# Exchanging the halves of the rotary embedding with four scaled 32-row copies on ScalarE instead of a permutation product on TensorE

## The chip, the cores and the metric

The kernel runs on one core of a Trainium2 chip. The metric is the device time of one execution, in microseconds (us). Three runs of the kernel before took 2546.53, 2548.67 and 2551.98 us; the median is 2548.67 us. The engines are named as the profile names them: PE is TensorE's matrix product and PEld its weight load, DVE is VectorE, ACT is ScalarE, POOL is GpSimd, SP is the engine whose queue loads the weights.

## The reference

One inference step of a two-layer decoder trunk for 1024 prompt tokens and 8 sample tokens of width 1024, all in float32. Layer 0 is gated linear attention beside cross-attention into 256 memory tokens, then a SwiGLU network. Layer 1 is windowed attention with three dilations over shared keys and values, beside the same kind of memory attention, then a SwiGLU network. What the change touches are the queries (12 heads) and the shared keys (4 heads) of layer 1, which are normed per head of 64 and rotated:

```
def rope(x, pos):                       # half = 32
    x1, x2 = xf[..., :half], xf[..., half:]
    return concatenate([x1 * cos - x2 * sin, x2 * cos + x1 * sin], axis=-1)

qd = rope(rms_norm(qd.reshape(Bn, T, 12, 64), b_g_q), pos)
k  = rope(rms_norm(k.reshape(Bn, T, 4, 64), g_k), pos)
```

The norm's gain is a number per channel, and the norm's root is a number per token and head, so both can be multiplied in before or after the rotation.

## The kernel before

Activations lie with channels on the 128 partitions and the 1032 tokens along the row. A tile holds 128 channels, that is two heads, and a row is handled in three chunks of 344 tokens (`CH`). Every product of a weight tile with a chunk is done as three products of split numbers (lines 666 to 668) for each of eight blocks of 128 channels: 24 matmuls into one PSUM bank. Each engine works through its own instructions in program order and waits on semaphores for the others.

The change lies in the projections of layer 1. The loop over `STEPS_B` has 36 steps n = 0 to 35 (12 tiles by 3 chunks). Step n makes one tile and chunk in bank n % 3. Of the first 30 steps, 24 are key or query tiles and get the rotary embedding (`ROPE_B`: n = 2, 5 and 8 to 29); the other six are queries of the memory attention. Each engine runs the same loop, a step behind one another:

- PE at step n: the 24 matmuls (`step_product`), then `head_sum` for the step before (line 692: a product with ones that adds squares over each head, into bank 6; it waits until DVE has applied the norm of the step before that, since bank 6 holds its root), then the exchange of halves for the step before (line 1113: a product of `turn_in` with the permutation matrix `swap`, into bank 7), then a part of the memory attention.
- ACT at step n: `kept(n)`, which waits for the product and for a rotary step writes the bank, times the gain, to `turn_in` (line 1738) and the squares to `hsq` (line 1364); then the logarithm and exponential that make the root for step n-1 (lines 1323, 1325); then its part of the memory attention.
- DVE at step n: bank times gain times cosine (line 2310, after `hsq`), then for step n-1 the exchanged rows times sine in bank 7 (line 2318), the sum (line 2321) and the multiplication by the root (line 2330, or 2327 for tiles stored in turned order), then its part of the memory attention.

The memory attention takes a block of 128 tokens every third step. At n = 6, 9, ..., 27 PE makes its scores (line 732), DVE their maxima (lines 1917 and 1920) and ACT the four exponentials (line 1412, which stand ahead of `kept(n+1)` in ACT's order). At n+1 DVE inverts the sums and scales the probabilities (lines 1926 and 1932). At n+2 PE transposes them (line 740, which waits for line 1932) and ACT copies them out (line 1421). At n+4 PE makes the outputs (line 752).

Of the kernel before, what the change touches and what calls it, by code (L numbers as in the profile page):

```python
# [22 lines left out]
ACT = mybir.ActivationFunctionType  # L23
ALU = mybir.AluOpType
# [7 lines left out]
CH = T // 3  # L32
# [38 lines left out]
def chunk(c):  # L71
    return slice(c * CH, (c + 1) * CH)
# [76 lines left out]
def trunk_program(nc, x_d, mem_d, w_d, cst_d, lvl_d, tri_d, gain_d, gate2_d, rope_d, state_d,  # L149
# [3 lines left out]
    with ctx:  # L153
# [23 lines left out]
        swap = cst[:, 384:512]  # L177
        smp_col = cst[:, 512:520]
        smp_head = cst[:, 520:776].rearrange("p (t m) -> p t m", t=2)
        gain = at("gain", [P, NG], O_C + 4128)  # L180
# [3 lines left out]
        turn_in = at("turn_in", [P, 2, CH], O_C + 15360)  # L184
# [45 lines left out]
        rope = at("rope", [P, 2, T], O_L + 8 * ROW)  # L230
# [59 lines left out]
        banks = [bank(i) for i in range(8)]  # L290
# [15 lines left out]
        s_ev = sem("evacuated")  # L306
# [21 lines left out]
        s_rope, s_rsw, s_rc, s_rs_ = (sem("rope_" + n) for n in ("landed", "swapped", "cos", "sin_and_sum"))  # L328
# [63 lines left out]
        ROPE_B = [i for i, (t, c) in enumerate(STEPS_B[:NB_NORM]) if t not in B_M]  # L392
# [21 lines left out]
        EV_KV = 8 + 3 * NA_IN  # L414
# [242 lines left out]
        def _(pe):  # L657
# [124 lines left out]
            for n, (t, c) in enumerate(STEPS_A):  # L782
# [4 lines left out]
                if n in MEM_TURN:  # L787

                    i = MEM_TURN.index(n)
# [305 lines left out]
            for n, (t, c) in enumerate(STEPS_B):  # L1095
                if n < 3:
                    pe.wait_ge(s_down, 24 * JFF - 5 + n)
                if n - 3 in ROPE_B:
                    pe.wait_ge(s_rc, ropes_before(n - 2))
                step_product(U_KV, EV_KV, NORM_KV, n, t, c)  # L1100
                if n == 0:
                    pe.wait_ge(s_down, 24 * JFF - 2)
                    norm_sum(NORM_KV + 1, HK, CH)
                if n == 2:
                    norm_sum(NORM_KV + 2, HK, CH)
                if 1 <= n <= NB_NORM:
                    head_sum(HN_B + n - 1, CH)
                if n - 1 in ROPE_B:
                    i = ROPE_B.index(n - 1)
                    pe.wait_ge(s_ev, EV_KV + n)  # L1110
                    if i:
                        pe.wait_ge(s_rs_, 2 * i)
                    pe.matmul(banks[7][:, 0:CH], swap, turn_in[:, i % 2], start=True, stop=True).then_inc(s_rsw, 1)
                mem_attention(1, mq_b, n)
                if n in SMP_PE:
                    pe.wait_ge(s_hn, rope_done(-1))
                    mem_samples(1, SMP_PE.index(n))
# [100 lines left out]
            i = 0  # L1218
# [95 lines left out]
        def _(act):  # L1314
# [415 lines left out]
            def kept(n):  # L1730

                t, c = STEPS_B[n]
                tile_ready(act, MM_KV, U_KV, t, c)
                if n in ROPE_B:
                    i, g = ROPE_B.index(n), HEAD_B[n][1]
                    if i >= 2:
                        act.wait_ge(s_rsw, i - 1)
                    nc.scalar.activation(turn_in[:, i % 2], banks[n % 3][:, 0:CH], ACT.Copy, scale=gain[:, g:g + 1]).then_inc(s_ev, 1)
                    head_square(HN_B + n, banks[n % 3][:, 0:CH])
                else:  # L1740
                    nc.scalar.activation(place_b(t, c), banks[n % 3][:, 0:CH], ACT.Copy).then_inc(s_ev, 1)
                    if n < NB_NORM:
                        act.wait_ge(s_ev, EV_KV + n + 1)
                        head_square(HN_B + n, HEAD_B[n][0])
# [102 lines left out]
        def _(dve):  # L1847
# [447 lines left out]
            for n in range(3 * NB_IN):  # L2295
# [16 lines left out]
                if n - 1 in ROPE_B:  # L2312
# [1 line left out]
                    x, g, c = HEAD_B[n - 1]  # L2314
                    i = ROPE_B.index(n - 1)
                    turned, root = banks[7][:, 0:CH], banks[6][:, 0:CH]
                    dve.wait_ge(s_rsw, i + 1)
                    nc.vector.tensor_tensor(turned, turned, rope[:, 1, chunk(c)], ALU.mult).then_inc(s_rs_, 1)
                    dve.wait_ge(s_rc, i + 1)
                    dve.wait_ge(s_rs_, 2 * i + 1)  # L2320
                    nc.vector.tensor_tensor(x, x, turned, ALU.add).then_inc(s_rs_, 1)
# [75 lines left out]
            i = 0  # L2397
# [200 lines left out]
```

## Time and profile before

| what | value |
|---|---|
| median of three runs | 2548.67 us |
| span of the profiled execution, first to last instruction | 2545.9 us |
| PE busy | 2475.8 us (97%) |
| DVE busy | 1042.9 us (41%) |
| ACT busy | 518.2 us (20%) |
| POOL busy | 908.2 us (36%) |
| mean granted clock of TensorE | 0.988 of full speed |
| share of PE in the chain that ended last | 90% |

The span is the time between the first and the last instruction of one profiled execution; the time of a run is taken around it. The busy share says how much of the span an engine had an instruction in flight. The granted clock has two levels here, 1.00 (2.4 GHz) and 0.50 (1.2 GHz), and a number between them is a mean over a stretch. The projections of layer 1 lie at about 1390 to 1592 us of the span.

### The profile page before, as it was taken

Reading aid. Unit: us, or ns where it says so; the run is one execution under the profiler, and the core shown is the slowest. Engines: PE = TensorE matmul, PEld = TensorE weight load, DVE = VectorE, ACT = ScalarE, POOL = GpSimd, SP = SyncE. Lnnn points to the kernel's source line nnn. Section 1 sums busy time; section 2 is a strip of 40 time slices with the busy share of each in tenths; the row PEclk is TensorE's granted clock in tenths of the full one; section 3 lists DMA queues with packets and bytes.
Section 4 is the critical chain, followed back from the end, with each engine's and each line's share of the span. In section 5 each row is a group of like instructions: output and inputs, shape, how many; then the busy total and the mean of one; then the engine's idle time right before and its main releaser. Section 6 shows DMA issues by size and latency. Waiting matters only on the chain.

```text
span 2545.9 us, 40380 instructions
## 1 busy us (share of the span) xinstructions
PE 2475.8 (97%) x16301; PEld 2374.8 (93%) x16301; DVE 1042.9 (41%) x1651; ACT 518.2 (20%) x1118; POOL 908.2 (36%) x449
## 2 busy tenths in 40 slices
PE   7999998899999999999999999999999999999999
PEld 6899987789999999999999888679999999999999
DVE  5321228844533333333336454515533333333333
ACT  5432235532100000000003443123200000000000
POOL 4322335333344433433334331301433433334332
PEclk9999999999999999999999999999999999999999
DMA  6111132141111111111111401410111111111112
GB/s 214 45 42 34 50 125 65 54 148 42 42 50 49 49 41 49 42 49 49 41 50 51 157 26 56 142 67 9 57 44 50 41 49 49 42 49 41 49 41 75
DMA packets 41170, 154.53 MB, mean 61 GB/s; under 512 B 4832, under 2 KB 11616, under 8 KB 38896
## 3 DMA queue, kind: packets, MB, share of 16 engines
q1 hardware_dynamic: 33456, 116.49, 14.0%
q10 hardware_dynamic: 7616, 36.63, 3.8%
q8 instruction: 75, 1.23, 0.2%
q14 instruction: 23, 0.19, 0.0%
HBM read 134.77 MB, written 18.33 MB: 60 GB/s over the span
## 4 chain that ended last, share of the span: by engine, by line
PE 90%; DVE 5%; ACT 2%; issue 2%; DMA 1%; DVEq 0%; ACTq 0%; SPq 0%
PE bank L666 26%; PE bank L668 26%; PE bank L667 26%; PE bank L864 1%; PE bank L1291 1%; PE bank L1152 1%; PE bank L1264 1%; PE bank L692 1%; PE bank L1261 1%; PE bank L732 1%; DVE x_lo L1876 1%; PE bank L685 1%; PE bank L752 1%; PE bank L1286 1%; PE bank L740 1%
## 5 line engine op out<-in xcount | busy, mean ns | idle before, releaser
L666 PE MATMUL bank<-x_hi,w_hi 128*128 128x344 f32 (+1 forms) x3272 | 1060.3, 324 | 12.8 <-DVE x_lo L1900 5.5
L668 PE MATMUL bank<-x_hi,w_lo 128*128 128x344 f32 (+1 forms) x3272 | 1045.8, 320 | 0.0
L667 PE MATMUL bank<-x_lo,w_hi 128*128 128x344 f32 (+1 forms) x3272 | 1045.7, 320 | 0.0
L548 POOL TENSOR_TENSOR w_hi<-w_raw,zero 128x1024 fp32r<-128x1024 f32 x176 | 340.1, 1932 | 1435.8 <-PE bank L668 1396.7
L666 PEld LDWEIGHTS bank<-x_hi,w_hi 128*128 128x128 f32 x3272 | 618.0, 189 | 27.0 <-issue 23.2
L667 PEld LDWEIGHTS bank<-x_lo,w_hi 128*128 128x128 f32 x3272 | 617.8, 189 | 2.1 <-issue 0.5
L668 PEld LDWEIGHTS bank<-x_hi,w_lo 128*128 128x128 f32 x3272 | 618.0, 189 | 0.0
L550 POOL TENSOR_TENSOR w_lo<-w_raw,w_hi 128x1024 fp32r<-128x1024 f32 x176 | 433.4, 2463 | 13.8
L2220 DVE TENSOR_TENSOR hid<-sil,bank 128x344 f32<-128x344 f32 x132 | 67.5, 512 | 775.5 <-PE bank L668 740.5
L666 PE MATMUL bank<-hid_hi,w_hi 128*128 128x344 f32 x1056 | 340.1, 322 | 1.2 <-issue 1.2
L667 PE MATMUL bank<-hid_lo,w_hi 128*128 128x344 f32 x1056 | 337.6, 320 | 0.0
L668 PE MATMUL bank<-hid_hi,w_lo 128*128 128x344 f32 x1056 | 337.5, 320 | 0.0
L2235 DVE TENSOR_TENSOR h<-h,bank 128x344 f32<-128x344 f32 x528 | 256.7, 508 | 150.6 <-PE bank L668 150.6
L1698 ACT ACTIVATE sil<-bank 128x344 f32<-128x344 f32 x132 | 60.2, 458 | 855.7 <-PE bank L668 855.7
L2224 DVE TENSOR_TENSOR hid_lo<-hid,hid_hi 128x344 fp32r<-128x344 f32 x132 | 214.1, 1645 | 7.9 <-ACT hid_hi L1705 7.6
L666 PEld LDWEIGHTS bank<-hid_hi,w_hi 128*128 128x128 f32 x1056 | 198.5, 188 | 2.7 <-issue 1.4
L668 PEld LDWEIGHTS bank<-hid_hi,w_lo 128*128 128x128 f32 x1056 | 199.0, 188 | 0.0
L667 PEld LDWEIGHTS bank<-hid_lo,w_hi 128*128 128x128 f32 x1056 | 198.2, 188 | 0.1
L1705 ACT ACTIVATE hid_hi<-hid 128x344 fp32r<-128x344 f32 x132 | 64.7, 492 | 443.5 <-DVE hid L2220 443.5
L864 PE MATMUL bank<-dqk 128*128 128x128 f32 x448 | 64.6, 305 | 17.7 <-DVE s_acc L2054 8.6
L864 PEld LDWEIGHTS bank<-dqk 128*128 128x128 f32 x448 | 60.3, 216 | 22.4 <-DVE s_acc L2054 11.1
L576 POOL TENSOR_TENSOR dec<-b_cum 128x512 f32<-128x512 f32 x28 | 32.3, 1153 | 88.1 <-DVE b_cum L1952 35.8
(310 smaller groups left out, 1769.1 us busy)
## 6 DMA issues: line engine op xcount, KB each, us to landing
w_raw<-in_w SPq DMA_DIRECT2D x187, 512.0 KB, 3.4
h<-in_x SPq DMA_DIRECT2D x3, 1376.0 KB, 8.0
h_spill<-h ACTq DMA_DIRECT2D x1, 4128.0 KB, 11.8
h<-h_spill ACTq DMA_DIRECT2D x1, 4128.0 KB, 13.7
g_spill<-ring ACTq DMA_DIRECT2D x6, 516.0 KB, 2.7
h<-in_x ACTq DMA_DIRECT2D x1, 3096.0 KB, 9.9
st_ring<-in_state SPq DMA_DIRECT2D x4, 768.0 KB, 4.4
out_sstate<-st_ring SPq DMA_DIRECT2D x4, 768.0 KB, 3.3
```

The source lines that it names most:

```text
L548: nc.gpsimd.tensor_tensor(w_hi[:, s], w_raw[:, s], zero[:].broadcast_to([P, 1024]), ALU.add).then_inc(s_whi, 1)
L550: nc.gpsimd.tensor_tensor(w_lo[:, s], w_raw[:, s], w_hi[:, s].bitcast(F32), ALU.subtract).then_inc(s_wlo, 1)
L576: nc.gpsimd.tensor_tensor(dlo, ref, lo_, ALU.subtract)
L666: pe.matmul(out, wh, xh, start=(i == 0), stop=False)
L667: pe.matmul(out, wh, xl, start=False, stop=False)
L668: mm = pe.matmul(out, wl, xh, start=False, stop=(i == n - 1))
L864: mm = pe.matmul(out, decayed_of(n)[:, cols], decayed_of(n)[:, cols], start=True, stop=True)
L1698: nc.scalar.activation(sil[:, c], banks[c][:, 0:CH], ACT.Silu).then_inc(s_sil, 1)
L1705: nc.scalar.activation(hid_hi[:, f, chunk(c)], hid[:, c], ACT.Copy).then_inc(s_hhi, 1)
L2220: nc.vector.tensor_tensor(hid[:, c], sil[:, c], banks[3 + c][:, 0:CH], ALU.mult).then_inc(s_hid, 1)
L2224: nc.vector.tensor_tensor(hid_lo[:, f, chunk(c)], hid[:, c], hid_hi[:, f, chunk(c)].bitcast(F32), ALU.subtract).then_inc(s_hlo, 1)
L2235: nc.vector.tensor_tensor(h[:, m, chunk(c)], h[:, m, chunk(c)], banks[n % 6][:, 0:CH], ALU.add).then_inc(s_down, 1)
```

## The change

The product with `swap` goes. ACT now writes the exchanged rows itself: four activations, each of which reads 32 partitions of the bank and writes them, times their gain, to the other half of the same head in `turn_in`. The gain is taken from the rows that are read. DVE's multiplication by the sine reads `turn_in` instead of bank 7 and still writes bank 7. ACT's wait for a free `turn_in` buffer is now on DVE's multiplication by the sine (`s_rs_`) and no longer on the product (`s_rsw`); DVE's wait on the product becomes a wait on the last copy (`s_ev`).

```
                 if 1 <= n <= NB_NORM:
                     head_sum(HN_B + n - 1, CH)
-                if n - 1 in ROPE_B:
-                    i = ROPE_B.index(n - 1)
-                    pe.wait_ge(s_ev, EV_KV + n)
-                    if i:
-                        pe.wait_ge(s_rs_, 2 * i)
-                    pe.matmul(banks[7][:, 0:CH], swap, turn_in[:, i % 2], start=True, stop=True).then_inc(s_rsw, 1)
                 mem_attention(1, mq_b, n)
...
                     if i >= 2:
-                        act.wait_ge(s_rsw, i - 1)
-                    nc.scalar.activation(turn_in[:, i % 2], banks[n % 3][:, 0:CH], ACT.Copy, scale=gain[:, g:g + 1]).then_inc(s_ev, 1)
+                        act.wait_ge(s_rs_, 2 * (i - 2) + 1)
+                    for q in range(4):
+                        rows, into = slice(32 * q, 32 * q + 32), slice(32 * (q ^ 1), 32 * (q ^ 1) + 32)
+                        op = nc.scalar.activation(turn_in[into, i % 2], banks[n % 3][rows, 0:CH], ACT.Copy, scale=gain[rows, g:g + 1])
+                    op.then_inc(s_ev, 1)
                     head_square(HN_B + n, banks[n % 3][:, 0:CH])
...
-                    dve.wait_ge(s_rsw, i + 1)
-                    nc.vector.tensor_tensor(turned, turned, rope[:, 1, chunk(c)], ALU.mult).then_inc(s_rs_, 1)
+                    dve.wait_ge(s_ev, EV_KV + n)
+                    nc.vector.tensor_tensor(turned, turn_in[:, i % 2], rope[:, 1, chunk(c)], ALU.mult).then_inc(s_rs_, 1)
```

ScalarE's order before, from `kept(n)` of a step that also has scores of the memory attention to the root made in the next step:

```order
L1738 ACTIVATE turn_in<-bank,gain 128x344
L1364 ACTIVATE hsq<-bank 128x344
L1323 ACTIVATE bank<-bank 128x344
L1325 ACTIVATE bank<-bank 128x344
L1412 ACTIVATE bank,mem_st<-bank,mem_st 128x256 x4
L1738 ACTIVATE turn_in<-bank,gain 128x344
L1364 ACTIVATE hsq<-bank 128x344
L1323 ACTIVATE bank<-bank 128x344
L1325 ACTIVATE bank<-bank 128x344
```

The same place on ScalarE in the changed kernel, whose lines are numbered a few lower:

```order
L1734 ACTIVATE turn_in<-bank,gain 32x344 x4
L1358 ACTIVATE hsq<-bank 128x344
L1317 ACTIVATE bank<-bank 128x344
L1319 ACTIVATE bank<-bank 128x344
L1406 ACTIVATE bank,mem_st<-bank,mem_st 128x256 x4
L1734 ACTIVATE turn_in<-bank,gain 32x344 x4
L1358 ACTIVATE hsq<-bank 128x344
L1317 ACTIVATE bank<-bank 128x344
L1319 ACTIVATE bank<-bank 128x344
```

One copy of 128 rows has become four of 32 rows, ahead of the squares; nothing else moved. On TensorE the end of the same step, with the scores behind it, is this in the kernel before:

```order
L667 MATMUL bank<-x_lo,w_hi 128x344
L668 MATMUL bank<-x_hi,w_lo 128x344
L692 MATMUL bank<-hsq,cst 128x344
L1113 MATMUL bank<-turn_in,cst 128x344
L732 MATMUL bank<-mk_t,mq_b 128x256 x4
L666 MATMUL bank<-x_hi,w_hi 128x344
```

And in the changed kernel:

```order
L667 MATMUL bank<-x_lo,w_hi 128x344
L668 MATMUL bank<-x_hi,w_lo 128x344
L692 MATMUL bank<-hsq,cst 128x344
L732 MATMUL bank<-mk_t,mq_b 128x256 x4
L666 MATMUL bank<-x_hi,w_hi 128x344
```

The product of line 1113 is gone there and in the 23 other rotary steps; the rest of TensorE's order, and the order of DVE, POOL and SP, is as it was.

## Rows read from the trace of the kernel before

**Rows 1.** Windows, steps 9 to 29: us, busy us by engine, granted clock, DMA.

```profile
core 0: us, PE busy (x) PEld busy (x) DVE busy (x) ACT busy (x) POOL busy (x), PEclk, DMA share, GB/s
1441.05:1568.12 127.07, 127.07 (x814) 110.60 (x813) 69.32 (x144) 55.76 (x154) 38.56 (x19) 1.00 0.10 30
```

**Rows 2.** Timeline of PE, steps 15 to 18: start, us, engine, line, operation.

```profile
1477.51 0.74 PE L692 MATMUL bank<-hsq,cst 128*128 128x344 f32 x2
...
1483.70 0.74 PE L692 MATMUL bank<-hsq,cst 128*128 128x344 f32 x2
...
1489.86 0.74 PE L692 MATMUL bank<-hsq,cst 128*128 128x344 f32 x2
1490.43 0.74 PE L1113 MATMUL bank<-turn_in,cst 128*128 128x344 f32 x2
1491.01 1.04 PE L740 MATMUL bank<-cst,pr_b 128*128 128x128 f32 x8
...
1495.66 0.74 PE L692 MATMUL bank<-hsq,cst 128*128 128x344 f32 x2
```

**Rows 3.** Timeline of ACT, steps 15 and 16.

```profile
1477.71 0.55 ACT L1738 ACTIVATE turn_in<-bank,gain 128x344 f32<-128x344 f32 x1 [2.69 <-PE bank L668]
1478.16 0.45 ACT L1364 ACTIVATE hsq<-bank 128x344 f32<-128x344 f32 x1
1478.49 0.46 ACT L1323 ACTIVATE bank<-bank 128x344 f32<-128x344 f32 x1
...
1482.32 0.45 ACT L1412 ACTIVATE bank<-bank,mem_st 128x256 f32<-128x256 f32 x1 [2.89 <-DVE mem_st L1920]
...
1484.13 0.56 ACT L1738 ACTIVATE turn_in<-bank,gain 128x344 f32<-128x344 f32 x1
1484.56 0.47 ACT L1364 ACTIVATE hsq<-bank 128x344 f32<-128x344 f32 x1
```

**Rows 4.** Timeline of DVE, steps 15 and 16.

```profile
1478.64 0.58 DVE L2310 SCALAR_TENSOR_TENSOR q_b<-bank,gain,rope 128x344 f32<-128x344 f32 x1 [3.57 <-ACT hsq L1364]
...
1480.37 0.51 DVE L2330 TENSOR_TENSOR q_b<-q_b,bank 128x344 f32<-128x344 f32 x1
1480.79 1.28 DVE L1917 TENSOR_REDUCE mem_st<-bank 128x2 f32<-128x512 f32 x2
1482.11 0.17 DVE L1920 TENSOR_SCALAR mem_st<-mem_st 128x4 f32<-128x4 f32 x1
1485.07 0.58 DVE L2310 SCALAR_TENSOR_TENSOR q_b<-bank,gain,rope 128x344 f32<-128x344 f32 x1 [2.79 <-ACT hsq L1364]
...
1486.79 0.51 DVE L2330 TENSOR_TENSOR q_b<-q_b,bank 128x344 f32<-128x344 f32 x1
1487.22 0.17 DVE L1926 RECIPROCAL mem_st<-mem_st 128x4 f32<-128x4 f32 x1
1487.43 1.29 DVE L1932 TENSOR_TENSOR pr_b<-bank,mem_st 128x512 f32<-128x512 f32 x2
```

**Rows 5.** Timeline of ACT at 373 us: two activations in a row.

```profile
373.22 0.99 ACT L1446 ACTIVATE ring<-bank,gain 128x344 f32<-128x344 f32 x2 [5.51 <-DMA g_spill<-ring]
```

**Rows 6.** Instructions of line 1486 by form: duration ns min/median/max.

```profile
L1486 ACT ACTIVATE ring<-bank x36: 457/458/460, 215.9 to 362.3; 128x344 f32<-128x344 f32 x36
...
L1486 ACT ACTIVATE glr<-bank x3: 430/435/447, 67.0 to 97.1; 16x344 f32<-16x344 f32 x3
```

**Rows 7.** Timelines at 1416 us: a root applied on DVE, and `head_sum` behind it.

```profile
1415.97 0.51 DVE L2330 TENSOR_TENSOR k_b<-k_b,bank 128x344 f32<-128x344 f32 x1
...
1416.63 0.82 PE L692 MATMUL bank<-hsq,cst 128*128 128x344 f32 x2 [0.93 <-DVE k_b L2330]
```

**Rows 8.** Timeline of PE at three of its waits.

```profile
272.26 0.63 PE L805 MATMUL bank<-cst,ring 128*128 128x128 f32 x4 [1.40 <-DVE vs_a L1983]
...
1389.37 2.55 PE L685 MATMUL bank<-sq,cst 128*128 128x344 f32 x8 [0.59 <-DVE sq L1859]
...
1402.15 4.27 PE L685 MATMUL bank<-sq,cst 128*128 128x344 f32 x8 [2.10 <-DVE sq L1859]
```

**Rows 9.** Windows of PE behind two of these waits: granted clock third from last.

```profile
273.00:277.00 4.00, 4.00 (x29) 1.00 0.33 126
...
1402.00:1405.00 3.00, 2.85 (x5) 0.56 0.01 6
```

## The prediction

> **What bounds the kernel now.** I read the page's busy shares first: PE is busy for 97% of the span and holds 90% of the chain that ended last, so an edit counts by what it does to PE's row of work. Then the stretch that the change touches. From step 9 to step 29 PE is busy for all of the 127.07 us, at the full clock of 1.00, while ACT is busy for 55.76 and DVE for 69.32 us [rows 1]. PE never waits there, so each product taken away is worth its full length, as long as ACT and DVE keep up. They have room in their totals; whether they have it in their order is the question.
>
> PE's timeline shows a pattern of three steps, tied to the memory attention: `head_sum` starts at 1477.51, 1483.70, 1489.86 and again at 1495.66, that is after 6.19, 6.16 and 5.80 us, 18.15 us for the three [rows 2]. The stretch of rows 1 is seven such rounds (7 x 18.15 = 127.05).
>
> **What goes.** The exchange product runs from 1490.43 to the next instruction at 1491.01, 0.58 us [rows 2]. There are 24 of them. The one in step 3 gives nothing: PE then waits for DVE in step 4 anyway, for 0.93 us [rows 7], longer than 0.58. The ones in steps 6 and 30 lie in stretches where PE is late, and give 0.58 each. The other 21 lie in the seven rounds, where a round that PE alone bounds would shrink to 18.15 - 3 x 0.58 = 16.41 us.
>
> **What comes.** Each rotary step has four copies on ACT instead of one, ahead of the squares. I need c, the time from the start of one copy to the start of the next. The old copy of 128 rows took 0.55 us and the squares began 0.45 us after it [rows 3]. Two activations of the same width that also take an operand per partition last 0.99 us together; with 0.55 for the last, the second began 0.44 us after the first [rows 5]. Fewer rows hardly help: a plain copy of 16 rows by 344 took 435 ns against 458 for 128 rows [rows 6]. So c is 0.44. Its bounds are 0.33, the distance from the squares to the next activation [rows 3], and 0.55, copies that don't overlap at all.
>
> The Trainium skill (ScalarE: Activation LUTs, What ACT_TABLE_LOAD costs) gives an activation with one pointer operand 280 ns plus 0.833 ns per column, and an overlap of 93 ns: by it c would be 0.280 + 0.287 - 0.093 = 0.47, an estimate. The trace's 0.44 for this form is shorter and I keep it; with the page's figure the forecast would be about 1.4 us later.
>
> The three extra copies cost ACT 3 x 0.44 = 1.32 us a step, 27.7 us in the 21 steps. That fits beside 55.76 busy us in 127. But they stand in a row of dependences that closes on PE, which I now follow through one round. Zero is the `head_sum` of a step with scores (1477.51), and each distance is read off the start times [rows 3, 4]:
>
> - the first copy starts 0.20 later; four copies take 4c; from the squares to DVE's cosine product 0.48; on to the root's multiplication (line 2330) 1.73; on to the maxima 0.42, to line 1920 1.32, to ACT's first exponential 0.21; from there to `kept` of the next step 1.81, since the exponentials stand ahead of it;
> - again 4c; squares to cosine 0.51; to the root's multiplication 1.72; to the inversion 0.43, to the scaling of the probabilities 0.21, which lasts 1.29;
> - then PE may transpose: DVE's end at 1416.48 and PE's start at 1416.63 give 0.15 for the signal [rows 7]; from the transposes to the `head_sum` that ends the round 4.65 (1491.01 to 1495.66 [rows 2]).
>
> The sum without the copies is 15.13 us. With one copy in each place (2 x 0.44) it is 16.01, under the 18.15 that PE takes: this chain has 2.1 us of air today, and no wait shows. With four it is 15.13 + 8 x 0.44 = 18.65. A `head_sum` that had to wait lasted 0.82 us against 0.74 for the others [rows 7, 2], so I add 0.08: 18.73 us. PE alone would need 16.41. The new chain sets the round, and the round is 0.58 us longer than before, not 1.74 shorter.
>
> PE waits twice in it. Its `head_sum` two steps on would be free at 6.19 + 6.16 - 1.16 = 11.19, but needs the root applied: 0.20 + 4c + 0.48 + 1.73 + 0.42 + 1.32 + 0.21 + 1.81 + 4c + 0.51 + 1.72, plus 0.51 for the multiplication and 0.15 for the signal, is 12.58. It waits 1.4 us. After its 0.58 the transposes could start at 13.2 and get their operand at 15.13 - 4.65 + 3.52 = 14.0: a second wait of 0.8 us.
>
> Other queues: behind the copies on ACT stand the squares and the root of the step before. The root is ready at about 3.3, and DVE asks for it at 4.2, so it stays covered. ACT's new wait, on DVE's multiplication by the sine of two rotary steps ago, is met by the time `kept` starts (DVE does that multiplication 0.5 us after the cosine product of the step before); in the third step it is met at 11.3 and ACT is free to start at 11.4, nearly a tie, and off the chain. The sine product reads SBUF instead of PSUM: line 2330 with its bank operand and line 2318 last 0.51 alike, so I count zero; if it cost or gave 0.05, a round would move by 0.1.
>
> Sum: 7 x 0.58 = +4.1, less 2 x 0.58 = 1.2, is +2.9 us before the clock is looked at. Seven rounds at c = 0.33 give 6 x 0.11 = 0.66 less each, -1.7 in all; at c = 0.55, +7.5.
>
> **The clock.** PE's waits are now 2.2 us within 2.8. In the trace a wait of 2.10 us was followed by a granted clock of 0.56 in the next 3 us (2.4 to 1.2 GHz), and the eight products there took 4.27 us where the same eight took 2.55 at full clock: 1.7 us lost [rows 8, 9]. A single wait of 1.40 left the clock at 1.00 [rows 8, 9]. The new pair lies between these cases, nearer to the first, so I expect the clock to fall in some rounds and not in others. I take four of the seven: 4 x 1.7 = 6.9 us. In all 2.9 + 6.9 = +9.8 us.
>
> The sum is made against the profiled execution, whose span is 2545.9; the median of the runs lies 2.8 us above it. I add the difference to the median: 2548.7 + 9.8 = 2558.5 us.
>
> **The rivals.**
>
> - Chain as worked out, clock never falls: +2.9, 2551.6 us. For it: the two waits are parted by a product, and neither alone reaches 2.10. Against it: together they exceed it.
> - Clock falls in every round: 2.9 + 7 x 1.7 = +14.8, 2563.5 us. For it: each round has the same pair of waits.
> - Cheaper copies (the other side): four copies of 32 rows cost little more than one of 128, because they use different rows. Even at the bound of 0.33 the result is -1.7 (2547.0 us), no measurable change. Faster by more than 0.2% needs rounds under 17.6 us, that is 15.21 + 2 x 0.44 + 6c < 17.6, c under 0.25. At c = 0.20 the rounds take 17.29 and the total is 7 x -0.86 - 1.2 = -7.2, 2541.5 us. Against it stands the copy of 16 rows at 435 ns [rows 6].
> - PE stays the bound, because a link that I read as dependence is not one: 23 x 0.58 = -13.3, 2535.4 us. For it speaks only the low busy time of ACT and DVE [rows 1]; against it, each link is a wait in the code or the order of one engine.
>
> **How the numbers follow.** Chances: forecast, with the clock falling in two to six rounds, 0.43; chain with at most one fall 0.24; falls in all rounds, or copies near 0.55 together with falls, 0.15; copies near 0.33 without falls 0.06; copies under 0.25, 0.08; PE still the bound 0.04. A measurement of this kernel tells a change of about 0.2%, 5.1 us, from none. Slower than that are the first and third case and 0.03 of the second, where a little more than 2.9 us comes with the one fall: 0.61. Faster are the two last: 0.12. Between are the rest of the second and the copies at 0.33: 0.21 + 0.06 = 0.27. The range 2546 to 2566 holds the forecast, both clock cases and the copies at 0.33, and leaves out the two fast cases and a slow tail. The likeliest case alone spans 2555 to 2562.
>
> **What would show it.** Right: 96 copies of about 0.54 us in place of 24; in the rounds, PE idle before `head_sum` two steps after the scores (released by line 2327 or its twin for turned tiles), about 1.4 us, seven times; PE idle before the transposes, released by the scaling of the probabilities, about 0.8 us; `head_sum` to `head_sum` over three steps 18.7 us, and 20.4 where the granted clock drops below 1.00; the first exponential 6.1 us after the `head_sum` of its step instead of 4.8. Wrong: no waits of PE in the stretch and rounds near 16.4 us; or copies that start 0.2 us apart; or rounds of 18.7 with the clock at 1.00 throughout, which would leave only the 2.9 us.

## The result and the profile after

The changed kernel takes 2578.72 us (median of 4 runs, 2574.59 to 2579.94), beside 2548.96 for four runs of the kernel before. The recorded ratio is 1.0124, interval 1.0104 to 1.0143; here and below it is not the plain quotient of the two medians (1.0117), and the difference lies within the intervals. It is slower by 29.8 us, where 9.8 were forecast and the range ended at 2566. The direction was right; the size was three times too small.

The page of the changed kernel (busy time and share of each engine, the granted clock in tenths, the shares of the chain that ended last):

```profile
span 2578.1 us, 40333 instructions
PE 2479.2 (96%) x16253; PEld 2377.2 (92%) x16253; DVE 1054.2 (41%) x1651; ACT 560.7 (22%) x1190; POOL 909.4 (35%) x449
PEclk9999999999999999999999998989999999999999
PE 86%; DVE 7%; ACT 4%; issue 2%; DMA 1%; DVEq 0%; ACTq 0%; SPq 0%
```

PE's share of the chain fell from 90% to 86%. The windows of the seven rounds, and of one of them (us, busy us of PE, PEld, DVE, ACT, POOL, granted clock, DMA share, GB/s), answer to [rows 1]:

```profile
1441.57:1601.08 159.51, 131.44 (x772) 113.50 (x771) 80.33 (x146) 93.16 (x217) 39.40 (x19) 0.89 0.07 24
...
1487.42:1509.36 21.94, 18.11 (x112) 15.51 (x111) 11.16 (x19) 13.34 (x31) 6.25 (x3) 0.92 0.07 25
```

The stretch grew from 127.07 to 159.51 us, +32.4, and the span from 2545.9 to 2578.1, +32.2: all of the loss lies here. The rounds took 22.64, 23.21, 21.94, 22.99, 23.44, 23.84 and 21.45 us. PE, which never waited, is now idle for 28 of the 159.5 us, and its clock is 0.89 on the mean. DVE is busy for 80.33 us where it was busy for 69.32, although it has nearly the same instructions (146 and 144 in the two windows); that the forecast had not foreseen at all.

PE's timeline through the third round (start, us) answers to [rows 2]:

```profile
1487.42 0.74 PE L692 MATMUL bank<-hsq,cst 128*128 128x344 f32 x2
...
1493.03 0.74 PE L692 MATMUL bank<-hsq,cst 128*128 128x344 f32 x2
...
1502.60 1.49 PE L692 MATMUL bank<-hsq,cst 128*128 128x344 f32 x2 [3.83 <-DVE q_b L2327]
1503.92 1.85 PE L740 MATMUL bank<-cst,pr_b 128*128 128x128 f32 x8
...
1509.36 0.74 PE L692 MATMUL bank<-hsq,cst 128*128 128x344 f32 x2
```

The `head_sum` two steps on, at 1502.60, waits 3.83 us and not 1.4, and then runs at half the clock (1.49 us instead of 0.74). In some rounds `head_sum` still runs at the full clock (0.82 us at 1524.80) and the transposes behind it do not (1.97 us instead of 1.04). ACT's timeline in the same round, against [rows 3]:

```profile
1487.61 2.20 ACT L1734 ACTIVATE turn_in<-bank,gain 32x344 f32<-32x344 f32 x4 [3.81 <-PE bank L668]
1489.84 0.46 ACT L1358 ACTIVATE hsq<-bank 128x344 f32<-128x344 f32 x1
...
1494.01 0.45 ACT L1406 ACTIVATE bank<-bank,mem_st 128x256 f32<-128x256 f32 x1 [2.89 <-DVE mem_st L1917]
...
1495.73 0.21 ACT L1406 ACTIVATION_READ_ACCUMULATOR bank<-bank,mem_st 128x1 f32 x1
1495.97 0.54 ACT L1734 ACTIVATE turn_in<-bank,gain 32x344 f32<-32x344 f32 x1
...
1498.19 0.46 ACT L1358 ACTIVATE hsq<-bank 128x344 f32<-128x344 f32 x1
```

DVE's, against [rows 4], and POOL's at the same time:

```profile
1490.33 0.58 DVE L2307 SCALAR_TENSOR_TENSOR q_b<-bank,gain,rope 128x344 f32<-128x344 f32 x1 [6.65 <-ACT hsq L1358]
1490.82 0.52 DVE L2315 TENSOR_TENSOR bank<-turn_in,rope 128x344 f32<-128x344 f32 x1
...
1492.06 0.51 DVE L2327 TENSOR_TENSOR q_b<-q_b,bank 128x344 f32<-128x344 f32 x1
...
1498.68 0.58 DVE L2307 SCALAR_TENSOR_TENSOR q_b<-bank,gain,rope 128x344 f32<-128x344 f32 x1 [4.71 <-ACT hsq L1358]
1499.17 2.05 DVE L2315 TENSOR_TENSOR bank<-turn_in,rope 128x344 f32<-128x344 f32 x1
...
1501.94 0.51 DVE L2327 TENSOR_TENSOR q_b<-q_b,bank 128x344 f32<-128x344 f32 x1
```

```profile
1498.94 1.89 POOL L548 TENSOR_TENSOR w_hi<-w_raw,zero 128x1024 fp32r<-128x1024 f32 x1 [16.88 <-PE bank L668]
1500.92 2.50 POOL L550 TENSOR_TENSOR w_lo<-w_raw,w_hi 128x1024 fp32r<-128x1024 f32 x1
```

Two things are to be seen. Four copies and the start of the squares lie 2.23 us apart (1487.61 to 1489.84), 0.557 a copy, where 0.44 was taken. And the sine product of the second step takes 2.05 us where the one eight us earlier took 0.52: it starts 0.23 us after a product of POOL and ends 0.39 after it. All instructions of the two lines (minimum, median and maximum in ns) say the same:

```profile
L1734 ACT ACTIVATE turn_in<-bank,gain x96: 538/540/542, 1400.9 to 1594.0; 32x344 f32<-32x344 f32 x96
...
L2315 DVE TENSOR_TENSOR bank<-turn_in,rope x24: 510/614/2048, 1415.5 to 1597.8; 128x344 f32<-128x344 f32 x24
```

PE's waits from 1385 to 1620 (total, times, longest):

```profile
PE bank L692 <- DVE q_b L2324: 15.4, 4, 4.4
PE bank L692 <- DVE q_b L2327: 7.7, 2, 3.8
PE bank L692 <- DVE k_b L2327: 5.3, 2, 3.8
```

Eight waits before `head_sum`; seven are those of the rounds (3.83 three times, 4.08 twice, 4.44, 2.79).

The chain from 1487.42 to the waiting `head_sum`, link by link, beside the distances of the prediction:

| link | forecast | after |
|---|---|---|
| `head_sum` to the first copy | 0.20 | 0.19 |
| four copies, to the squares | 1.76 | 2.23 |
| squares, cosine, root applied, maxima, line 1917, exponential | 0.48+1.73+0.42+1.32+0.21 | 0.49+1.73+0.43+1.31+0.21 |
| exponentials, to the copies | 1.81 | 1.96 |
| four copies, to the squares | 1.76 | 2.22 |
| squares to cosine | 0.51 | 0.49 |
| cosine to root applied, with the sine product between | 1.72 | 3.26 |
| root applied to `head_sum` | 0.66 | 0.66 |
| sum | 12.58 | 15.18 |

The links that nothing touched agree within 0.02 us. Three terms are off: the copies by 0.93, the step from the exponentials to the copies by 0.15, the sine product by 1.54. From there to the end of the round it is 6.76 us instead of the 6.15 that the forecast's sum leaves (18.73 - 12.58); in this stretch the granted clock is low.

### The profile page after: what moved, and what is told of

Same layout as the page of the kernel before. It is cut to its first block, busy times and chain, and to the rows that moved or that the text cites. A ratio compares the mean times of both kernels' runs of the same rounds, so it can differ in the third digit from the quotient of the medians.

```text
span 2578.1 us, 40333 instructions
## 1 busy us (share of the span) xinstructions
PE 2479.2 (96%) x16253; PEld 2377.2 (92%) x16253; DVE 1054.2 (41%) x1651; ACT 560.7 (22%) x1190; POOL 909.4 (35%) x449
## 4 chain that ended last, share of the span: by engine, by line
PE 86%; DVE 7%; ACT 4%; issue 2%; DMA 1%; DVEq 0%; ACTq 0%; SPq 0%
PE bank L666 25%; PE bank L668 25%; PE bank L667 25%; PE bank L864 1%; ACT turn_in L1734 1%; PE bank L1285 1%; PE bank L1146 1%; PE bank L1258 1%; PE bank L740 1%; PE bank L1255 1%; DVE x_lo L1873 1%; PE bank L685 1%; DVE bank L2315 1%; PE bank L1280 1%; PE bank L692 1%
```

## The experiments

The theory after the comparison: the chain of the prediction sets the rounds, and three things lengthen it beyond the forecast: copies that do not overlap, the sine product held by POOL, and a clock that falls in every round. The rivals are that the crossing of rows makes a copy dear; that four activations load ACT too much wherever they stand; that the low clock costs little by itself. All kernels are edits of the changed kernel.

**Sine product from bank 7.** What it reads from PSUM is not the exchanged rows, so the rotary values differ.

```
-  nc.vector.tensor_tensor(turned, turn_in[:, i % 2], rope[:, 1, chunk(c)], ALU.mult)
+  nc.vector.tensor_tensor(turned, turned, rope[:, 1, chunk(c)], ALU.mult)
```

> The changed kernel, but DVE multiplies what stands in bank 7 by the sine instead of turn_in (so the exchanged rows are left out of the result; the four copies are still made and waited for). Theory: the sine product has two SBUF operands in the changed kernel and is held while POOL splits or scales a weight (2.05 us instead of 0.51 in the second step of most rounds). With one operand in PSUM it takes 0.51 everywhere, PE's wait before head_sum shrinks from 3.8 to about 2.3 us, a round from 22.8 to about 20 to 21 us, and the time is 2557 to 2568 us, depending on how often the clock still falls. Rival (the long sine products only fill time in which DVE would wait anyway): within 2 us of the changed kernel's 2578.7.

Measured: 2566.11 us, a ratio of 1.0092 (1.0060 to 1.0125), 12.6 us less than the changed kernel. Line 2315 and the window of the rounds:

```profile
L2315 DVE TENSOR_TENSOR bank<-bank,rope x24: 502/514/518, 1412.8 to 1581.5; 128x344 f32<-128x344 f32 x24
```

```profile
1438.90:1584.78 145.88, 126.43 (x772) 108.56 (x771) 69.36 (x146) 93.12 (x217) 38.50 (x19) 0.93 0.08 26
```

The longest product is now 518 ns, although POOL's product of line 548 runs beside it as before (1490.75 to 1492.64, the sine product 1490.98 to 1491.49). DVE's busy time is back at 69.36 us. It is the second operand in SBUF that makes DVE wait for POOL. The waits before `head_sum` fell to 2.3 to 3.2 us, and the clock rose from 0.89 to 0.93 with them: one cause feeds the other. Two of the seven rounds, the first and the fifth, kept a clock of 1.00 behind waits of 2.29 and 2.80 us; the others had 0.85 to 0.92.

**One copy, with either operand.** Two kernels in which one activation of 128 rows, not exchanged, stands for the four; the first reads bank 7, the second `turn_in`. Both leave the exchange out.

```
-  for q in range(4):
-      rows, into = slice(32 * q, 32 * q + 32), slice(32 * (q ^ 1), 32 * (q ^ 1) + 32)
-      op = nc.scalar.activation(turn_in[into, i % 2], banks[n % 3][rows, 0:CH], ACT.Copy, scale=gain[rows, g:g + 1])
-  op.then_inc(s_ev, 1)
+  nc.scalar.activation(turn_in[:, i % 2], banks[n % 3][:, 0:CH], ACT.Copy, scale=gain[:, g:g + 1]).then_inc(s_ev, 1)
```

> The changed kernel with one copy of 128 rows, not exchanged, and DVE reading bank 7 (the exchange is left out of the result): only the permutation product is gone. Theory: PE is the bound again, 23 products of 0.58 us go, -13.3 us, 2535.6 us, rounds of 16.4 us and no wait of PE in the stretch. Rival (something else than the copies and the SBUF read slows the stretch, such as the new waits): well above 2540.

> The changed kernel with one copy of 128 rows, not exchanged, and DVE still reading turn_in from SBUF (the exchange is left out of the result). Theory: the chain without the extra copies is 16.0 us plus 1.5 us for the sine product held by POOL, 17.5 us against 16.4 that PE needs, so rounds of about 17.5 us and -5 us, 2544 us, with the clock hardly falling. Rival (the SBUF read costs nothing by itself): as with bank 7, 2535.6 us.

Measured: 2531.36 us (0.9953, 0.9940 to 0.9966) and 2530.38 us (0.9953, 0.9937 to 0.9970), with rounds of 16.42 to 16.43 us in the first four of both. PE's only wait in the seven rounds is 0.32 us before the transposes of the sixth, which takes 16.96. The product's removal is worth what the forecast gave it when PE is the bound, 3 x 0.58 a round. The second expectation missed: the product from SBUF was to cost time here too. It costs none, since it falls elsewhere in POOL's rhythm. POOL's product of line 548 starts at 1483.73 and the sine product on the chain at 1480.25, ahead of it; a later one, off the chain, is hit and lasts 0.99 us. The hold is a matter of when POOL happens to run, and the longer chain of the changed kernel moved its own product into POOL's time.

**Copies that don't cross.** Four copies of 32 rows, each to the rows that it reads; the exchange is left out.

```
-  rows, into = slice(32 * q, 32 * q + 32), slice(32 * (q ^ 1), 32 * (q ^ 1) + 32)
+  rows, into = slice(32 * q, 32 * q + 32), slice(32 * q, 32 * q + 32)
```

> The changed kernel with the four copies of 32 rows writing the rows they read (the exchange is left out of the result). If the crossing of row groups is what keeps the copies from overlapping, they start 0.44 us apart again, a round is 0.9 us shorter and the time is about 2572 us or less. If it is that each copy starts at another row group than the one before it, they stay 0.555 us apart and the time is the changed kernel's 2578.7 us. The second is the theory.

Measured: 2579.05 us (1.0142, 1.0109 to 1.0174), as the changed kernel. ACT at the second step's copies:

```profile
1494.27 0.45 ACT L1406 ACTIVATE bank<-bank,mem_st 128x256 f32<-128x256 f32 x1
1494.62 0.21 ACT L1406 ACTIVATION_READ_ACCUMULATOR bank<-bank,mem_st 128x1 f32 x1
1494.72 2.18 ACT L1734 ACTIVATE turn_in<-bank,gain 32x344 f32<-32x344 f32 x4
1496.92 0.46 ACT L1358 ACTIVATE hsq<-bank 128x344 f32<-128x344 f32 x1
```

The crossing costs nothing: 2.18 us for four. One difference shows. The first copy here reads and writes rows from 0 on, like the instruction before it, and starts 0.11 us before that one's end; in the changed kernel it writes from row 32 on and starts 0.03 us after it (1495.94, then 1495.97). That is the 0.15 us of the table.

**Copies behind the root.** ACT makes the squares and the root first, then the four copies, which wait for DVE's cosine product (`s_rc`).

```
                     head_square(HN_B + n, banks[n % 3][:, 0:CH])
...
+                if n in ROPE_B:
+                    exchanged(n)
...
+            def exchanged(n):
+                i, g = ROPE_B.index(n), HEAD_B[n][1]
+                act.wait_ge(s_rc, i + 1)
+                if i >= 2:
+                    act.wait_ge(s_rs_, 2 * (i - 2) + 1)
+                for q in range(4):
+                    ...
```

> The changed kernel with the same four copies, but moved on ACT behind the squares and behind the root of the step before (they also wait for DVE's cosine product, which reads the same bank). The result is the full one. Theory: the order was what hurt; the copies now end 4.5 us after the head_sum of their step, before the first exponential at 4.8, and are off the chain, which is 15.1 + 2 x 0.33 (squares in place of copies) + up to 1.5 for the held sine product, about 17 us; PE needs 16.4. Rounds of 16.4 to 17.3 us, time 2536 to 2542 us. Rival (ACT's 93 busy us are what slows the stretch, wherever they stand): above 2560 us.

Measured: 2534.44 us, 0.9960 (0.9947 to 0.9974): faster than the kernel before by 11.9 us (its median beside this run is 2546.30), and 1.6 us below the range expected.

```profile
1440.21:1555.20 114.99, 114.99 (x772) 102.70 (x771) 77.45 (x146) 93.79 (x217) 40.17 (x19) 1.00 0.10 33
```

```profile
1473.27 0.46 ACT L1358 ACTIVATE hsq<-bank 128x344 f32<-128x344 f32 x1 [0.40 <-PE bank L668]
1473.84 0.44 ACT L1317 ACTIVATE bank<-bank 128x344 f32<-128x344 f32 x1
1474.32 0.44 ACT L1319 ACTIVATE bank<-bank 128x344 f32<-128x344 f32 x1
1474.78 2.20 ACT L1732 ACTIVATE turn_in<-bank,gain 32x344 f32<-32x344 f32 x4
1477.62 0.45 ACT L1406 ACTIVATE bank<-bank,mem_st 128x256 f32<-128x256 f32 x1 [0.64 <-DVE mem_st L1924]
```

ACT is busy for 93.79 us, no less than the 93.16 of the changed kernel, and PE is busy for all of the 114.99 us at full clock. The copies take the same 2.20 us. So the load on ACT is no cause; the place of the copies in its order is. Behind the root they run while DVE works, and ACT is idle for another 0.64 us before the exponentials can start; ahead of the squares, squares, root and exponentials all wait for them. The longest sine products here (1.43 us, at 1485.45) stand in the third step, off the chain; the one of the second step, at 1480.52, takes 0.52.

**Squares first, root last.** Only the squares move ahead; the copies stay ahead of the root.

```
+                    head_square(HN_B + n, banks[n % 3][:, 0:CH])
+                    act.wait_ge(s_rc, i + 1)
...
-                    head_square(HN_B + n, banks[n % 3][:, 0:CH])
```

> As the last one, but the copies stand between the squares and the root of the step before. The result is the full one. Theory: the root is then late: ready 4.7 us after head_sum where DVE asks for it at 2.9, so each of the two places on the chain still grows by about 1.8 us; the chain is 15.1 + 0.7 + 3.6 + 1.5, about 21 us, PE waits and the clock falls: 2560 to 2575 us. Rival (only the cosine product's start matters): as with the copies behind the root, 2536 to 2542 us.

Measured: 2561.92 us (1.0071, 1.0048 to 1.0094), rounds of 20.6 to 20.8 us (the last 20.1), waits before `head_sum` of 1.9 to 2.6. Half a move gives half the loss back. What is left is the root, and a clock of 0.93 over the seven rounds: DVE, ready to apply it, waits 2.15 us for it in the first step (until 1466.12) and 2.16 in the second (until 1474.26), since ACT makes it behind the four copies. The sine products of the second steps are not held in this kernel (0.52 us).

**Into bank 7.** As behind the root, and the copies write the PSUM bank where the sine product is formed; the exchanged rows never touch SBUF.

```
-  op = nc.scalar.activation(turn_in[into, i % 2], banks[n % 3][rows, 0:CH], ACT.Copy, scale=gain[rows, g:g + 1])
+  op = nc.scalar.activation(banks[7][into, 0:CH], banks[n % 3][rows, 0:CH], ACT.Copy, scale=gain[rows, g:g + 1])
...
-  nc.vector.tensor_tensor(turned, turn_in[:, i % 2], rope[:, 1, chunk(c)], ALU.mult)
+  nc.vector.tensor_tensor(turned, turned, rope[:, 1, chunk(c)], ALU.mult)
```

> As the copies behind the root, but they write to bank 7 (one buffer, so they wait for DVE's sum of the step before), and DVE reads bank 7: no operand pair in SBUF. The result is the full one. Theory: the chain loses the 1.5 us of the held sine product and PE alone sets the round: 16.4 us, 2535.6 us (-13.3). Rival (the wait for the sum delays the copies until they run into the exponentials): 2540 to 2550 us.

Measured: 2533.48 us, 0.9954 (0.9942 to 0.9965), 12.8 us faster than before.

```profile
1443.39:1558.47 115.08, 115.04 (x772) 102.77 (x771) 69.99 (x146) 89.26 (x217) 38.94 (x19) 1.00 0.10 33
```

```profile
L1732 ACT ACTIVATE bank<-bank,gain x96: 502/505/509, 1411.0 to 1557.2; 32x344 f32<-32x344 f32 x96
```

DVE's 77.45 busy us fall to 69.99 (no product is held), a copy takes 505 ns instead of 540, and the time is that of the copies behind the root within the intervals: both effects are off the path once PE is the bound. The two kernels are equally fast within their intervals; this one leaves DVE less busy.

**Filler products.** The changed kernel with eight idle products of 128 by 256 on PE ahead of the `head_sum` that waits, into a free bank; first alone, then with the sine product from bank 7 (which leaves the exchanged values out). They do nothing but keep PE busy in the wait.

```
+                if n - 2 in MEM_AT[1] and n > 8:
+                    pe.wait_ge(s_ev, EV_KV + n - 1)
+                    pe.wait_ge(s_rc, ropes_before(n - 1))
+                    for k in range(NFILL):
+                        pe.matmul(banks[(n + 1) % 3][:, 0:256], ident, cst[:, 0:256], start=True, stop=True)
```

> The changed kernel with eight idle float32 products (128 x 256, into a free bank, overwritten later; no result of it is used) on PE ahead of the head_sum that waits 3.8 us in each of the seven rounds, about 3.4 us of work. Theory: the half clock behind that wait costs 2 to 3 us a round; with the wait filled the clock stays at 1.00 and the time falls by 10 to 20 us, to 2559 to 2569 us. Rival (the clock costs little, the chain all of it): the same time as the changed kernel or above, 2578 us and more.

> The changed kernel with both the filler products on PE and DVE reading bank 7 (the exchange is left out of the result). What is left is the chain with four copies that don't overlap: 15.1 + 8 x 0.557 = 19.6 us and about 0.2 for signals, a round of 19.7 to 19.9 us at full clock where PE alone bounds 16.4. Theory, that the three surcharges add: rounds of 19.8 us, time 2548.7 + 7 x 1.65 - 1.2, about 2557 to 2560 us. Rival (the held sine product and the clock are the same loss counted twice): about 2566 us as with one of them removed.

Measured: 2568.32 us (1.0096, 1.0067 to 1.0126) and 2556.93 us (1.0050, 1.0031 to 1.0068). PE in one round of the first, and the windows of the first and of the second:

```profile
1471.84 3.61 PE L1111 MATMUL bank<-cst 128*128 128x256 f32 x16
1475.82 0.82 PE L693 MATMUL bank<-hsq,cst 128*128 128x344 f32 x2 [0.38 <-DVE q_b L2333]
1477.14 1.09 PE L741 MATMUL bank<-cst,pr_b 128*128 128x128 f32 x8 [0.50 <-DVE pr_b L1935]
```

```profile
1439.43:1588.24 148.81, 142.35 (x885) 122.86 (x884) 80.51 (x146) 92.78 (x217) 39.39 (x19) 1.00 0.08 26
```

```profile
1436.80:1577.48 140.68, 140.09 (x885) 123.56 (x884) 69.47 (x146) 93.24 (x217) 38.57 (x19) 1.00 0.08 27
```

With the clock at 1.00 the seven rounds take 148.81 us instead of 159.51: the low clock alone costs 10.7 us. With the product from the bank they take 140.68: the hold costs 8.1 us by this difference. In the second kernel the filler itself ends late in the first three rounds: the transposes start 1.60 us after the scaling of the probabilities (1450.42, then 1452.02) and not 1.34 us as where nothing is in their way. These 0.26 us a round, 0.8 in all, belong to the experiment, so the hold is worth nearly 9; the six held products on the chain of the first kernel are together 8.6 us longer than 0.52 each. The second kernel's first rounds are 19.88 us.

**What makes a copy dear.** Four quarters of the columns with all 128 rows each; four pieces of 32 by 86 on the diagonal, each with another group of rows; and the changed kernel's copies without the gain. The first two read the sine product from bank 7; none of the three computes the rotary values.

```
-  op = nc.scalar.activation(turn_in[into, i % 2], banks[n % 3][rows, 0:CH], ACT.Copy, scale=gain[rows, g:g + 1])
+  op = nc.scalar.activation(turn_in[:, i % 2, 86 * q:86 * q + 86], banks[n % 3][:, 86 * q:86 * q + 86], ACT.Copy, scale=gain[:, g:g + 1])
```

> The changed kernel with four copies of all 128 rows and a quarter of the tokens each (86 columns), not exchanged, DVE reading bank 7 (the exchange is left out of the result). All four start at row 0. Theory: copies that start at the same row group overlap their neighbour by 0.1 us, so with 0.33 us for one (0.55 less 258 columns of the 344) they start about 0.23 us apart, and PE hardly waits: 2532 to 2536 us. Rival (activations with a gain operand in a run of four never overlap): 0.35 us apart.

```
+  op = nc.scalar.activation(turn_in[rows, i % 2, 86 * q:86 * q + 86], banks[n % 3][rows, 86 * q:86 * q + 86], ACT.Copy, scale=gain[rows, g:g + 1])
```

> As the one before, with the same 86 columns per copy, but each copy takes 32 rows only and each starts at another row group (32q); a quarter of the work is written, the rest of it and the exchange are left out of the result, DVE reads bank 7. Theory: the change of the starting row is what forbids the overlap: the copies last 0.33 us as before and start about 0.34 us apart, with no overlap. Rival (the number of rows or the run of four decides): the same distance as in the kernel with 128 rows each.

```
+  op = nc.scalar.activation(turn_in[into, i % 2], banks[n % 3][rows, 0:CH], ACT.Copy)
```

> The changed kernel with the four exchanged copies made without the gain operand (the gain of the exchanged half is left out of the result). Theory: a copy lasts 0.44 to 0.46 us as the plain copies do, and with changing row groups they start 0.46 us apart, so the chain of a round is 8 x 0.1 = 0.8 us shorter and the time about 2565 to 2574 us. Rival (the distance is a fixed 0.55 us whatever the operands): 2578 us.

Measured, one run each, beside a median of 2545.12 for the kernel before (whose eight runs span 2537.39 to 2549.40, so that only the third time says anything by itself): 2537.61, 2541.40 and 2556.67 us. The first lies 1.6 us above its expected range. One step's four copies in each (start, and us for the four):

```profile
1474.55 1.00 ACT L1733 ACTIVATE turn_in<-bank,gain 128x86 f32<-128x86 f32 x4 [2.52 <-PE bank L668]
```

```profile
1477.18 1.34 ACT L1734 ACTIVATE turn_in<-bank,gain 32x86 f32<-32x86 f32 x4 [2.68 <-PE bank L668]
```

```profile
1479.00 1.83 ACT L1734 ACTIVATE turn_in<-bank 32x344 f32<-32x344 f32 x4 [3.25 <-PE bank L668]
```

The medians of one copy are 336, 325 and 448 ns. Three distances between the starts of four follow from the last one's length: (1.00 - 0.336) / 3 = 0.22 us, (1.34 - 0.325) / 3 = 0.34 and (1.83 - 0.448) / 3 = 0.46. Copies that start at the same row overlap by 0.11 us; pieces of the same 86 columns that each start at another group of rows don't overlap at all, nor do those without the gain.

The first two kernels differ in the number of rows as well as in the start. The kernel before settles which of the two counts, with an activation of 16 rows from row 0 and one of 128 rows behind it:

```profile
67.02 0.43 ACT L1486 ACTIVATE glr<-bank 16x344 f32<-16x344 f32 x1
67.36 0.40 ACT L1364 ACTIVATE hsq<-mk_raw 128x256 f32<-128x256 f32 x1
```

The second starts 0.09 us before the end of the first, so few rows in the one ahead don't forbid the overlap; and the straight copy of 32 rows from row 0, above, overlaps the 128 rows ahead of it by 0.11. Two copies of 32 rows that start at the same row were not run.

The expectation for the last one missed, at least 8 us too high: a copy without the gain is 92 ns shorter, and eight of them stand in the chain of each round, 7 x 8 x 0.092 = 5.2 us. The sine product fares otherwise too: it lasts 2.18 us in the first round (at 1447.47), but 0.52 in the second (at 1469.45), now ahead of POOL's product, which starts at 1469.95. That round is 15.13 + 8 x 0.461 + 0.15 + 0.08 = 19.05 by the chain and 20.39 as measured, with a granted clock of 0.92. Its wait before `head_sum` is 1.56 us, with 0.50 before the transposes, close to the 1.4 and 0.8 that the prediction had:

```profile
1471.34 0.82 PE L692 MATMUL bank<-hsq,cst 128*128 128x344 f32 x2 [1.56 <-DVE q_b L2327]
1472.66 1.97 PE L740 MATMUL bank<-cst,pr_b 128*128 128x128 f32 x8 [0.50 <-DVE pr_b L1929]
```

The two small ones are a test of the chain itself. By the prediction's sum a round is 15.13 + 8c, and 0.08 more if `head_sum` waits. The quarters: 15.13 + 8 x 0.22 = 16.89; measured 16.87 and 16.89 (`head_sum` at 1440.59, 1457.46, 1474.35), without a wait before `head_sum` but with 0.24 before the transposes. The diagonal: 15.13 + 8 x 0.338 + 0.08 = 17.91; measured 17.80 and 17.78 (1441.40, 1459.20, 1476.98), with waits of 0.41. The filler kernel from bank 7: 15.13 + 4.46 for the copies + 0.15 = 19.74; measured 19.88, of which 0.26 is the late filler. The chain holds over 3 us of copy length, within 0.15 us, in the first three rounds. From the fourth on the rounds are longer than it says, up to 17.82, 18.70 and 20.59 in the sixth; why is told below.

## Why the prediction was wrong

Right, by its own steps:

- The product gives 0.58 us where PE is the bound: rounds of 16.42 to 16.43 in most of the rounds of four kernels, where 16.41 was worked out.
- Copies of fewer rows are hardly cheaper: 540 ns against 0.55.
- The chain over three steps, closed by the root and the exponentials behind the copies on ACT, sets the round. Its untouched links came within 0.02 us in the third round, and the waits before `head_sum` stand where they were forecast, released by the instructions that were named. The second wait, before the transposes, was forecast at 0.8 us; it was 0.5 in the first and fourth rounds and 0.2 in the seventh, and in the others `head_sum` at the low clock took its place.
- The tie in the third step, ACT's copies waiting for the sine product, became a wait of up to 1.85 us and stayed off the chain, as was said.

Wrong, three terms of the sum, and a smaller fourth that is told behind the three. The seven rounds, from the kernel before to the changed one:

| term | forecast | measured | by which run |
|---|---|---|---|
| chain as in the prediction | +4.1 | +4.1 | its links and the test above |
| copies that don't overlap, and the first of them | 0 | 7 x 1.09 = +7.6 | filler from bank 7, with +1.9 beside it |
| sine product held by POOL | 0 | +8.1 | filler, from SBUF against from bank 7 |
| clock | +6.9 | +10.7 | changed kernel against filler |
| sum | +11.0 | +32.4 | window of the seven rounds |

1. *"So c is 0.44. Its bounds are 0.33 ... and 0.55."* It was 0.557 with the way to the squares, at or past the upper bound. The row that gave 0.44 [rows 5] was of two activations with all 128 rows, and the overlap that it shows is lost when an instruction starts at another group of rows than the one before. The bound of 0.55 was in the range; the weight was put on the row of like operands, where the start rows were what differed. The price of the bound was short too: +7.5 counts six of the eight copies of a round and leaves the step from the last copy to the squares at 0.44, but that step lost its overlap as well (0.54 us long and more than that apart).
2. *"The sine product reads SBUF instead of PSUM ... so I count zero."* The comparison there was of two lines that both have a PSUM operand, bank and `q_b`; none with two SBUF operands was looked at. The page of the kernel before had one, in its list of the costliest groups:

```profile
L2224 DVE TENSOR_TENSOR hid_lo<-hid,hid_hi 128x344 fp32r<-128x344 f32 x132 | 214.1, 1645 | 7.9 <-ACT hid_hi L1705 7.6
```

   The same operation and width takes 1645 ns on the mean with two operands in SBUF (507 at the least, 1880 in the middle), and 0.51 us with one [rows 4]. That was the evidence. The Trainium skill (SBUF — State Buffer, "Who interferes with whom" and "Summary: rules for kernel authors") has the rule: a VectorE instruction with two SBUF inputs contends with a GpSimd instruction that reads SBUF, and the second of them to issue is blocked until the first finishes. The trace agrees: 2.05 us beside line 548, 0.52 without it, 0.51 beside it when one operand is in PSUM.
3. *"I take four of the seven: 4 x 1.7."* The granted clock was 0.85 to 0.93 in each of the seven, and this cost 10.7 / 7 = 1.5 us a round. The price of one fall was about right, their number was too low. It was judged by a wait of 1.4 us with another of 0.8 behind it, and the wait was 3.83. How many falls the forecast waits would have brought is not shown, but the runs stand on both sides of them: in the diagonal kernel, with waits of 0.41 to 1.33 (and 0.5 before the transposes), there is no fall; in the kernel without the gain, with waits from 1.56 up, the granted clock is 0.92 in each of the seven rounds. So this error may be only in part the first two again, passed on: four of seven was a guess between two rows, and no row told it from none or seven.

The remaining 1.9 us of the second row (140.7 - 127.1 - 4.1 - 7.6) can be read from the trace of the filler kernel from bank 7. The forecast took both links from the root's multiplication onward at 0.42 and 0.43 us [rows 4], from tiles that are not stored in turned order. From the fourth round on the tiles are turned, and the kernel before shows what that link is then:

```profile
1504.95 0.77 DVE L2327 TENSOR_TENSOR q_b<-stage,bank 128x344 f32<-128x344 f32 x1
1505.64 0.17 DVE L1926 RECIPROCAL mem_st<-mem_st 128x4 f32<-128x4 f32 x1
```

That is 0.69 us instead of 0.43. In the filler kernel the two links are together 0.26 us longer in the fourth round (where only the second tile is turned), 0.58 in the fifth, 0.57 in the sixth and 0.63 in the seventh, and in the sixth the multiplication starts another 0.35 us late, whose cause stays open: 2.4 us in all. The late filler adds 0.8. Against these, a round with neither is 19.62 us by its links where the forecast's terms give 19.82 (the transposes follow the scaling by 1.34 and not 1.44, and no `head_sum` there takes the 0.08 of a wait), -1.4 for seven. Together +1.8. The turned tiles are a fourth term, which the forecast did not have; before, when PE was the bound, they cost nothing (all seven rounds take 18.15 or 18.16 us).

Outside the rounds -1.2 us were forecast and the spans show -0.2, less than the runs differ among themselves.

Of the rivals, "clock falls in every round" named the right clock and was 15 us short for the same two reasons. "PE stays the bound" was given 0.04 and is what the same copies do behind the root: 2534.44, where it had said 2535.4. Its condition, a link that is no dependence, was not met: every link held. Moving the copies behind the root takes them off the chain instead, and then PE is the bound.

## What to carry to other kernels

Where an instruction gets a second operand from SBUF, look in the profile for the same form with two SBUF operands and for what POOL does beside it, before counting it as free; and take an activation's distance to the next only from rows whose start rows follow each other in the same way. An engine with much idle time can still lengthen the path: put added work behind the instruction that others wait for (here the root), which turned +1.2% into -0.4% with the same instructions. Read each link of a chain at every form that it has in the stretch, here the turned tiles. And where a forecast wait is uncertain, price its error with the clock that falls behind it.

## What the runs showed of the hardware

- ScalarE: the next activation starts 0.09 to 0.12 us before the end of the one before when both start at the same row (128x86: 0.336 long, 0.22 apart; 16x344 ahead of 128x256: 0.09), and not before the end when both the rows read and those written start at another group of 32 (32x86: 0.325 long, 0.34 apart; 32x344: 0.540 long, 0.55 apart). Another start of the rows written alone is enough to lose it (the first copy behind the exponentials, 0.02 to 0.03 us after the end in all seven rounds, against 0.11 to 0.12 before it in the straight kernel). Another start of the rows read alone occurs in no run.
- ScalarE: 540 ns for a copy of 32x344 with a gain into SBUF, 505 into PSUM, 448 without the gain into SBUF.
- VectorE and POOL: a product with two SBUF operands that starts 0.23 us after a POOL product of 1.89 us lasts 2.05 us instead of 0.51. The other way round, in the kernel without the gain, a POOL product of line 548 that starts 0.20 us after such a product (1531.34 after 1531.14) lasts 2.06 us instead of 1.89, and the one on VectorE 0.52.
- TensorE: after waits of 2.8 to 4.4 us in every round of the changed kernel the granted clock was 0.85 to 0.93 over the round, with half speed (1.2 GHz, `head_sum` 1.49 us for 0.74) in part of it; products that compute nothing in the wait held it at 1.00 and gave 10.7 us. The length of the wait alone doesn't tell: rounds with waits of 1.56 and 1.90 us had 0.92 (without the gain, squares first), others with 2.29 and 2.80 (sine product from bank 7) and 2.55 (squares first) had 1.00.
